# Moving 128 of 297 weight-splitting subtractions from VectorE to GpSimd in a two-block transformer kernel

## The chip, the cores and the metric
One core of a Trainium2 chip runs the whole program. The metric is device time in microseconds, the median of the runs. PE is TensorE (PEld its weight loads), DVE VectorE, ACT ScalarE, POOL GpSimd, SP SyncE, which here only issues DMAs.

## What is computed
Two transformer blocks, one after the other, on 256 positions of width 1024, in f32. The first has four branches (a spatial gate, gated linear attention, banded attention, a causal depthwise convolution), gates on them, an output projection, a feed-forward part with squared relu, and a gated embedding. The second has modulation by a vector `c`, an mLSTM and an attention branch, and a gated feed-forward part. Cut to what matters:

```
proj = einsum('bsd,dk->bsk', rms_norm(h, norm1_g), w_in)
y_a, y_b, y_c, y_d = gating(...), gla(...), attention(...), conv(...)
merged = sum over n of sigmoid(xn @ w_gate[n] + b_gate[n]) * (y_n @ w_branch[n])
h = h + merged @ w_out
h = h + square(relu(rms_norm(h) @ w_ff1)) @ w_ff2
h = h + sigmoid(rms_norm(h) @ w_ple_gate + b) * (p @ w_ple)
... second block: w_in_2, p_moba_2, p_mlstm_2, w_out_2, w_gate_2, w_up_2, w_down_2
out = rms_norm(x, normf_g)
```

## The kernel before
All weights together are one stream of 2384 tiles of 128 by 128 values. It is cut into 298 slabs of 8 tiles, 128 x 1024 values each, in the order in which the projections use them (`NAMES`: cg, ca, v, u, ... ff1, ff2, ple, pg, mq0, ... dn). A product in f32 is made from three faster products: each operand is split into a high part, rounded to the type fp32r, and a low part, what is left. PE then adds low x high, high x low and high x high in a PSUM bank (L867, L869, L870; the second letter pair names the weights, `whi` and `wlo`). When the weights are 512 columns wide as moving operand, the same stands in L841 to L843.

Each slab goes through four engines:
- SP loads it into `raw`, a ring of 5 (`load_slab`). It may overwrite a place once both parts of the slab five back are made.
- ACT makes `whi` (`high_part`, L1679), a ring of 4. It waits until PE has left the slab four back.
- DVE makes `wlo = raw - whi` (`low_part`, L900), also a ring of 4, and waits for the same and for `whi`.
- PE waits for both parts at the first tile of the slab.

The order is written by hand. `EVENTS` lists, for each projection, the slabs and the pairs of output banks in turn. Every engine walks through that list: at slab event n PE has finished slab n in program order, SP loads slab n+7, ACT splits n+4, DVE subtracts for n+3. Between these stand the pieces of side work. `STEPS` says after which slab event each piece of a task comes: `conv` (the depthwise convolution, taps on DVE, L970 and L973), `sg`, `gla`, `att`, `ada` (a product of a vector with a 1024 x 6144 matrix, whose rows DVE sums in `aacc`, L1189 and L1192), `xa`, `xb`, `x4` (the split of the normalized activations into `Ahi` and `Alo`) and others. Each engine runs its own list strictly in order, so a piece that waits holds up the low parts written behind it.

The activations are split too. `split_x` (DVE, L928 or L930, and L921) makes a tile t of 128 x 256, ACT rounds it, DVE subtracts, with four buffers `hv` for t. It runs at the very start (to `Yhi`, `Ylo`) and in `xa`. `split_shifted` (L948, L941) does it for `xb` and `x4`, where a shift is added as well.

POOL only fills constants and zeroes some borders. At the end (`after("dn")`) DVE multiplies the eight tiles of H with the reciprocal root (L1631), and SP stores them in four pairs.

Of the kernel before, what the change touches and what calls it, by code (L numbers as in the profile page):

```python
# [6 lines left out]
F32 = mybir.dt.float32  # L7
# [10 lines left out]
NRAW = 5  # L18
NHL = 4
# [176 lines left out]
def build(nc, A, out):  # L196
# [9 lines left out]
    with ctx:  # L206
# [126 lines left out]
        def col(name, i=0, p=slice(0, 128)):  # L333
            return cols[p, COFF[name] + i:COFF[name] + i + 1]
# [20 lines left out]
        g1_in, cols_in, mats_in, bc1_in, sgw_in, wa2_in, tb_in, pos_in, pT_in, bc2_in, stored = signals(  # L355
            "g1 cols_l mats_l bc1_l sgw_l wa2_l tb_l pos_l pT_l bc2_l stored")

        hi, lo_v, mm, drained_s, drained_v = signals("hi lo_v mm drained_s drained_v")

        sq, added, summed, root, rstd = signals("sq added summed root rstd")  # L360
        ones_v, pad_g, sgm_g, tbm_g, mpad_g = signals("ones_v pad_g sgm_g tbm_g mpad_g")

        xh_m, xh_s, xh_v = signals("xh_m xh_s xh_v")
        xa_m, xa_s, xa_v = signals("xa_m xa_s xa_v")
        xb_m, xb_s, xb_v = signals("xb_m xb_s xb_v")
        x4_m, x4_s, x4_v = signals("x4_m x4_s x4_v")
        ga_m, ga_s, ga_v = signals("gain_m gain_s gain_v")
# [13 lines left out]
        shift_s, shift_v, mqk_v, mqk_s = signals("shift_s shift_v mqk_v mqk_s")  # L381
        fin_v, fin_s, ifg_v, ifg_s, ifg_pe = signals("fin_v fin_s ifg_v ifg_s ifg_pe")
        ml_v, ml_s, ml_pe, rope_v, rope_pe = signals("ml_v ml_s ml_pe rope_v rope_pe")
        mo_s, gab_s, merge2_v, merge2_s = signals("mo_s gab_s merge2_v merge2_s")
        zg_v, zg_s, fg_s, out_v = signals("zg_v zg_s fg_s out_v")

        def landed(s):
            return raw_in[s % NRAW].at(s)

        def low(s):  # L390
            return lo_v.at(s)

        def drained(name, p):
            return (drained_s if drained_s.has(name, p) else drained_v).at(name, p)
# [1 line left out]
        def sync_program(sp):  # L396
            w = Waiting(sp)

            def load_slab(s):
                if s >= NRAW:  # L400
                    w.wait_ge(*hi.at(s - NRAW))
                    w.wait_ge(*low(s - NRAW))
                sp.dma_start(raw[:, s % NRAW, :], A["stream"][s]).then_inc(*raw_in[s % NRAW].up(s, by=16))

            def fetch(n):
                if n < 48:
                    if n >= 3:
# [24 lines left out]
            sp.dma_start(mats[:, :], A["mats"]).then_inc(*mats_in.up("in", by=16))  # L432
            for s in range(3, 7):
                load_slab(s)

            for name in NAMES:
                if name == "gq":
                    sp.dma_start(TB[:, :, :], A["TB"]).then_inc(*tb_in.up("in", by=16))
                if name == "ff1":
                    w.wait_ge(*mm.at("wo", 3))  # L440
                    sp.dma_start(posi, A["pos"]).then_inc(*pos_in.up("in", by=16))
                    sp.dma_start(pT, A["pT"]).then_inc(*pT_in.up("in", by=16))
                if name == "mq0":
                    w.wait_ge(*mm.at("pg", 3))
                    w.wait_ge(*added.at("A", 3))
                    sp.dma_start(bc2[:, :], A["bc2"]).then_inc(*bc2_in.up("in", by=16))
                for what, n in EVENTS[name]:
                    if what == "pair":
                        continue
                    for s in ((7, 8) if n == 1 else (n + 7,)):  # L450
                        if n >= 1 and n == int(n) and s < NS:
                            load_slab(int(s))
                    for task in steps.get(n, ()):
                        if task in tasks:
                            next(tasks[task], None)
                    if n == 7:
                        sp.dma_start(bc1[:, :], A["bc1"]).then_inc(*bc1_in.up("in", by=16))
                        sp.dma_start(sgw[:, :, :], A["sgw"]).then_inc(*sgw_in.up("in", by=16))
                        sp.dma_start(wa2[:, :], A["wa2"]).then_inc(*wa2_in.up("in", by=16))

            for p in range(4):
                w.wait_ge(*out_v.at(p))
                sp.dma_start(out[:, 2 * p:2 * p + 2, :], H[:, 2 * p:2 * p + 2, :]).then_inc(*stored.up(p, by=16))
            w.wait_ge(*stored.at(3))

        def tensor_program(pe):
# [261 lines left out]
            def ready(name, k):  # L728
                if name in ("cg", "ca"):
                    w.wait_ge(*xh_s.at(k))  # L730
                    w.wait_ge(*xh_v.at(k))
                    return Yhi[1 + k // 4][:, k % 4, :], Ylo[1 + k // 4][:, k % 4, :]
                if name == "br0":
                    w.wait_ge(*sg_s.at("hi", k // 2))
# [156 lines left out]
        def vector_program(v):  # L891
            w = Waiting(v)

            def low_part(s):
                if s >= NS:
                    return
                w.wait_ge(*hi.at(s))
                if s >= NHL:
                    w.wait_ge(*mm.at("slab", s - NHL))
                v.tensor_tensor(wlo[:, s % NHL, :], raw[:, s % NRAW, :], whi[:, s % NHL, :].bitcast(F32),  # L900
                                ALU.subtract).then_inc(*lo_v.up(s))
# [12 lines left out]
                w.wait_ge(*root.at(tag))  # L914
                v.reciprocal(dst, std).then_inc(*rstd.up(tag))  # L915

            def split_x(gain, rb, m_, s_, v_, hi_, lo_):

                def rest(k):
                    w.wait_ge(*s_.at(k))  # L920
                    v.tensor_tensor(lo_(k), hv[k % 4], hi_(k).bitcast(F32), ALU.subtract).then_inc(*v_.up(k))  # L921

                for k in range(8):
                    if k >= 4:
                        w.wait_ge(*v_.at(k - 4))
# [673 lines left out]
            def after(name):  # L1599
# [70 lines left out]
        def scalar_program(a):  # L1670
# [458 lines left out]

        def gpsimd_program(g):  # L2130
            w = Waiting(g)
            g.memset(ypad[:, :, 0:30], 0.0).then_inc(*pad_g.up("set"))
            w.wait_ge(*pad_g.at("set"))
            w.wait_ge(*sgw_in.at("in"))
            g.memset(sgw[64:128, :, 0:64], 0.0).then_inc(*sgm_g.up("set"))
            w.wait_ge(*sgm_g.at("set"))
            w.wait_ge(*tb_in.at("in"))
            g.memset(TB[0:64, :, 64:128], NEG).then_inc(*tbm_g.up("first"))
            w.wait_ge(*tbm_g.at("first"))
            g.memset(TB[0:64, :, 320:384], NEG).then_inc(*tbm_g.up("set"))  # L2140
            w.wait_ge(*tbm_g.at("set"))
            w.wait_ge(*mm.at("pg", 3))
            w.wait_ge(*added.at("A", 3))
            g.memset(mpad[:, :, 0:3], 0.0).then_inc(*mpad_g.up("set"))
# [131 lines left out]
```

## Time and profile before

| | us |
|---|---|
| median of 3 runs | 980.49 (980.21 to 981.08) |
| the profiled run | 980.21 |
| its span | 978.9 |
| PE busy | 924.2 (94%) |
| PE weight loads busy | 892.8 (91%) |
| DVE busy | 745.7 (76%) |
| ACT busy | 551.5 (56%) |
| POOL busy | 1.9 |
| moved by DMA | 188.8 MB, mean 193 GB/s |

The page gives busy time by engine for the whole span. The views by stretch give it for pieces of the span, and a piece in which one engine is busy nearly all the time is bound by it. The view of waits lists who stood idle for whom, and the chain that ended last leads back from the last instruction through whatever released it. PE's matmuls overlap, each lasts about 0.28 us in the records while the next one starts after about 0.12 us, so for PE the idle time says more than the busy time.

### The profile page before, as it was taken

To read this page: it belongs to the slowest core of one execution; us is meant where nothing else is said; L and a number is where in the kernel's file an instruction comes from. 1 tells how busy PE (TensorE), PEld (TensorE's weight loads), DVE (VectorE), ACT (ScalarE), POOL (GpSimd) and SP (SyncE) were. 2 spreads that over 40 slices of the span, in tenths; PEclk is the share of its full clock that TensorE was granted. 3 is DMA by queue.
4 is the path that set the end of the run, shared out by engine and by line. 5 is a ranking of instruction groups with operands and counts; after the bars stand their busy time and mean duration, and the time that the engine had idled before them with its cause. 6 is when DMAs were issued, how large, how long until landed. Compare 5 with 4: busy or idle time off the path is not lost.

```text
span 978.9 us, 18386 instructions
## 1 busy us (share of the span) xinstructions
PE 924.2 (94%) x7342; PEld 892.8 (91%) x7342; DVE 745.7 (76%) x1199; ACT 551.5 (56%) x789; POOL 1.9 (0%) x9
## 2 busy tenths in 40 slices
PE   5999998999999999999999779999999989999995
PEld 5998987899999999999999779989989989999995
DVE  6899989677566799988887789987667885555543
ACT  6565445667644676654444458658584564444442
POOL 0000000000000000000000000000000000000000
PEclk9999999999999999999999999999999999999998
DMA  6765534454464699988883345445344545555541
GB/s 241 230 186 207 162 126 151 130 194 149 154 208 134 211 346 331 393 315 319 314 301 115 111 158 172 151 148 157 128 132 154 187 154 193 196 196 192 183 141 44
DMA packets 52820, 188.77 MB, mean 193 GB/s; under 512 B 6000, under 2 KB 6784, under 8 KB 52608
## 3 DMA queue, kind: packets, MB, share of 16 engines
q1 hardware_dynamic: 52736, 187.60, 56.9%
q8 instruction: 59, 0.97, 0.4%
q14 instruction: 25, 0.20, 0.1%
HBM read 186.53 MB, written 1.05 MB: 192 GB/s over the span
## 4 chain that ended last, share of the span: by engine, by line
PE 64%; DVE 24%; ACT 7%; issue 4%; DMA 1%; SPq 0%; DVEq 0%; ACTq 0%
PE bank L867 20%; PE bank L870 19%; PE bank L869 19%; DVE wlo L900 8%; DVE cv L973 3%; ACT whi L1679 1%; DVE mqk L1250 1%; DVE nrm L915 1%; DVE scr L1084 1%; DVE t L948 1%; DVE Alo L941 1%; ACT L1687 0%; DMA araw<-in_ada 0%; DMA raw<-in_stream 0%; PE bank L608 0%
## 5 line engine op out<-in xcount | busy, mean ns | idle before, releaser
L900 DVE TENSOR_TENSOR wlo<-raw,whi 128x1024 fp32r<-128x1024 f32 x297 | 358.1, 1221 | 56.9 <-ACT whi L1679 56.4
L867 PE MATMUL bank<-Alo,whi 128*128 128x256 f32 x1312 | 373.1, 284 | 13.4 <-DVE wlo L900 9.0
L1679 ACT ACTIVATE whi<-raw 128x1024 fp32r<-128x1024 f32 x297 | 308.6, 1053 | 122.8 <-PE bank L870 112.5
L869 PE MATMUL bank<-Ahi,wlo 128*128 128x256 f32 x1312 | 367.2, 280 | 0.0
L870 PE MATMUL bank<-Ahi,whi 128*128 128x256 f32 x1312 | 366.8, 280 | 0.0
L867 PEld LDWEIGHTS bank<-Alo,whi 128*128 128x128 f32 x1312 | 247.3, 188 | 19.8 <-issue 17.5
L869 PEld LDWEIGHTS bank<-Ahi,wlo 128*128 128x128 f32 x1312 | 247.4, 189 | 0.7 <-issue 0.2
L870 PEld LDWEIGHTS bank<-Ahi,whi 128*128 128x128 f32 x1312 | 247.4, 189 | 0.0
L867 PE MATMUL bank<-Ylo,whi 128*128 128x256 f32 x256 | 76.1, 297 | 12.5 <-DVE wlo L1644 5.7
L870 PE MATMUL bank<-Fhi,whi 128*128 128x256 f32 (+1 forms) x288 | 81.5, 283 | 0.0
L869 PE MATMUL bank<-Fhi,wlo 128*128 128x256 f32 (+1 forms) x288 | 80.8, 281 | 0.0
L869 PE MATMUL bank<-Yhi,wlo 128*128 128x256 f32 x256 | 74.5, 291 | 0.0
L870 PE MATMUL bank<-Yhi,whi 128*128 128x256 f32 x256 | 74.4, 291 | 0.0
L867 PE MATMUL bank<-Flo,whi 128*128 128x256 f32 x256 | 72.7, 284 | 0.0
L867 PEld LDWEIGHTS bank<-Ylo,whi 128*128 128x128 f32 x256 | 50.7, 198 | 14.1 <-ACT Yhi L1692 7.3
L1192 DVE SCALAR_TENSOR_TENSOR aacc<-araw,csil,aacc 128x1024 f32<-128x1024 f32 x42 | 53.8, 1281 | 3.1 <-DMA araw<-in_ada 3.0
L869 PEld LDWEIGHTS bank<-Fhi,wlo 128*128 128x128 f32 x288 | 54.7, 190 | 0.0
L870 PEld LDWEIGHTS bank<-Fhi,whi 128*128 128x128 f32 x288 | 53.9, 187 | 0.0
L869 PEld LDWEIGHTS bank<-Yhi,wlo 128*128 128x128 f32 x256 | 51.0, 199 | 0.1
L870 PEld LDWEIGHTS bank<-Yhi,whi 128*128 128x128 f32 x256 | 50.8, 198 | 0.0
L973 DVE SCALAR_TENSOR_TENSOR cv<-ypad,cols,cv 128x256 f32<-128x256 f32 x120 | 50.7, 482 | 0.0
L870 PE MATMUL bank<-Uhi,whi 128*128 128x256 f32 x176 | 49.8, 283 | 0.0
(369 smaller groups left out, 1405.5 us busy)
## 6 DMA issues: line engine op xcount, KB each, us to landing
raw<-in_stream SPq DMA_DIRECT2D x297, 512.0 KB, 4.3
araw<-in_ada SPq DMA_DIRECT2D x48, 512.0 KB, 6.4
TB<-in_TB SPq DMA_DIRECT2D x1, 1536.0 KB, 7.4
H<-in_xT SPq DMA_DIRECT2D x4, 256.0 KB, 4.3
out<-H SPq DMA_DIRECT2D x4, 256.0 KB, 2.2
bc<-in_bc SPq DMA_DIRECT2D x1, 896.0 KB, 6.0
raw<-in_stream SPq DMA_DIRECT2D x4, 128.0 KB, 3.3
mats<-in_mats SPq DMA_DIRECT2D x1, 449.0 KB, 7.6
```

The costliest lines, as they stand in the source:

```text
L867: pe.matmul(os[j], wh, xl, start=k == 0 and (wide or j == 0), stop=False, skip_group_check=not wide)
L869: pe.matmul(os[j], wl, xh, start=False, stop=False, skip_group_check=not wide)
L870: i = pe.matmul(os[j], wh, xh, start=False, stop=k == K - 1 if wide else last, skip_group_check=not wide)
L900: v.tensor_tensor(wlo[:, s % NHL, :], raw[:, s % NRAW, :], whi[:, s % NHL, :].bitcast(F32), ALU.subtract).then_inc(*lo_v.up(s))
L915: v.reciprocal(dst, std).then_inc(*rstd.up(tag))
L941: v.scalar_tensor_tensor(out=Alo[:, k, :], in0=hv[k % 4], scalar=shift(k), in1=Ahi[:, k, :].bitcast(F32), op0=ALU.add, op1=ALU.subtract).t ...
L948: v.scalar_tensor_tensor(out=hv[k % 4], in0=H[:, k, :], scalar=gain(k), in1=rb, op0=ALU.mult, op1=ALU.mult).then_inc(*m_.up(k))
L973: v.scalar_tensor_tensor(out=o, in0=y, scalar=c, in1=o, op0=ALU.mult, op1=ALU.add).then_inc(*conv_v.up("tap", j, ct))
L1084: v.reciprocal(s, s).then_inc(*gla_v.up("r", hf))
L1192: v.scalar_tensor_tensor(out=o, in0=araw[:, i, :], scalar=csil[:, k:k + 1], in1=o, op0=ALU.mult, op1=ALU.add).then_inc(*ada_v.up(n))
L1250: v.scalar_tensor_tensor(out=o, in0=y, scalar=col("c2w", 4 * ct + c), in1=o, op0=ALU.mult, op1=ALU.add).then_inc(*mqk_v.up(p, c, j))
L1679: a.activation(whi[:, s % NHL, :], raw[:, s % NRAW, :], ACT.Copy).then_inc(*hi.up(s))
```

## The change
A set `POOL_LO` of slab numbers is added. For a slab in it the low part is made by POOL, with the same subtraction, in a new `low_part` of POOL's program, and a semaphore `lo_g` tells SP and PE of it; DVE's `low_part` leaves those slabs out. POOL walks through the same `EVENTS`, so its low parts stand in the same program order. The set has 128 of the slabs: the odd ones from 3 to 109, those that leave 2 when divided by 3 from 110 on, and some more, so that 166 to 177 and 235 to 239 are all in it.

In `split_x` of the start and of `xa`, POOL makes the low parts of the odd k, and DVE's tiles wait for that where they reuse a buffer. At the end POOL multiplies tiles 1, 3 and 5 of H. POOL's memsets of `sgw`, `TB` and `mpad` move to places between its low parts.

```diff
+POOL_LO = ({s for s in range(3, n_slabs()) if (s % 2 if s < 110 else s % 3 == 2)}
+           | {166, 168, 169, 171, 172, 174, 175, 177, 235, 237, 238})
...
         def low(s):
-            return lo_v.at(s)
+            return (lo_g if s in POOL_LO else lo_v).at(s)
...
             for p in range(4):
                 w.wait_ge(*out_v.at(p))
+                if p < 3:
+                    w.wait_ge(*out_g.at(p))
                 sp.dma_start(out[:, 2 * p:2 * p + 2, :], H[:, 2 * p:2 * p + 2, :]).then_inc(*stored.up(p, by=16))
...
             def low_part(s):
-                if s >= NS:
+                if s in POOL_LO or s >= NS:
                     return
...
+            def split_x(gain, rb, m_, s_, v_, g_, hi_, lo_):
                 def rest(k):
+                    if g_ and k % 2:
+                        return
...
                     if k >= 4:
-                        w.wait_ge(*v_.at(k - 4))
+                        w.wait_ge(*s_.at(k - 4))
+                        w.wait_ge(*(g_ if g_ and k % 2 else v_).at(k - 4))
...
-                        for k in (2 * p, 2 * p + 1):
+                        for k in ((2 * p, 2 * p + 1) if p == 3 else (2 * p,)):
                             i = v.tensor_tensor(H[:, k, :], H[:, k, :], rbc, ALU.mult)
...
         def gpsimd_program(g):
             w = Waiting(g)
+
+            def low_part(s):
+                if s not in POOL_LO or s >= NS:
+                    return
+                w.wait_ge(*hi.at(s))
+                if s >= NHL:
+                    w.wait_ge(*mm.at("slab", s - NHL))
+                g.tensor_tensor(wlo[:, s % NHL, :], raw[:, s % NRAW, :], whi[:, s % NHL, :].bitcast(F32),
+                                ALU.subtract).then_inc(*lo_g.up(s))
...
+            for name in NAMES:
+                if name == "mq0":
+                    w.wait_ge(*mm.at("pg", 3))
+                    w.wait_ge(*added.at("A", 3))
+                    g.memset(mpad[:, :, 0:3], 0.0).then_inc(*mpad_g.up("set"))
+                for what, n in EVENTS[name]:
+                    if what == "pair":
+                        continue
+                    if n == int(n) and n >= 1:
+                        for s in ((3, 4) if n == 1 else (int(n) + 3,)):
+                            low_part(s)
+                    for task in steps.get(n, ()):
+                        if task in tasks:
+                            next(tasks[task], None)
...
+            w.wait_ge(*rstd.at("r5"))
+            for p in range(3):
+                k = 2 * p + 1
+                w.wait_ge(*fg_s.at(p))
+                g.tensor_tensor(H[:, k, :], H[:, k, :], rbc, ALU.mult).then_inc(*out_g.up(p))
```

The two orders on DVE where the taps begin, in the projection v. `wlo` is the low part of a slab, `cv` the convolution's accumulator, `stat` and `merged` belong to the spatial gate. Before:

```order
L900 TENSOR_TENSOR wlo<-raw,whi 128x1024
L973 SCALAR_TENSOR_TENSOR cv<-ypad,cols,cv 128x256 x3
L1005 TENSOR_SCALAR merged<-merged,stat 128x512
L900 TENSOR_TENSOR wlo<-raw,whi 128x1024
L973 SCALAR_TENSOR_TENSOR cv<-ypad,cols,cv 128x256 x3
```

Now:

```order
L905 TENSOR_TENSOR wlo<-raw,whi 128x1024
L982 SCALAR_TENSOR_TENSOR cv<-ypad,cols,cv 128x256 x3
L1014 TENSOR_SCALAR merged<-merged,stat 128x512
L1008 TENSOR_REDUCE stat<-merged 128x1
L1010 TENSOR_SCALAR stat<-stat 128x1
L982 SCALAR_TENSOR_TENSOR cv<-ypad,cols,cv 128x256 x3
L1014 TENSOR_SCALAR merged<-merged,stat 128x512
L905 TENSOR_TENSOR wlo<-raw,whi 128x1024
```

Six taps stand between two low parts of DVE where three stood.

The two orders on DVE in task `xb`, at the projection mq0, where PE waits for `Alo`. `t` is the scaled tile, `mod` the shift. Before:

```order
L948 SCALAR_TENSOR_TENSOR t_0<-H,modg,nrm 128x256 x2
L941 SCALAR_TENSOR_TENSOR Alo<-t_0,mod,Ahi 128x256
L900 TENSOR_TENSOR wlo<-raw,whi 128x1024
L948 SCALAR_TENSOR_TENSOR t_1<-H,modg,nrm 128x256
L941 SCALAR_TENSOR_TENSOR Alo<-t_0,mod,Ahi 128x256
L948 SCALAR_TENSOR_TENSOR t_1<-H,modg,nrm 128x256
L941 SCALAR_TENSOR_TENSOR Alo<-t_1,mod,Ahi 128x256
L900 TENSOR_TENSOR wlo<-raw,whi 128x1024
```

Now:

```order
L957 SCALAR_TENSOR_TENSOR t_0<-H,modg,nrm 128x256 x2
L950 SCALAR_TENSOR_TENSOR Alo<-t_0,mod,Ahi 128x256
L957 SCALAR_TENSOR_TENSOR t_1<-H,modg,nrm 128x256
L950 SCALAR_TENSOR_TENSOR Alo<-t_0,mod,Ahi 128x256
L957 SCALAR_TENSOR_TENSOR t_1<-H,modg,nrm 128x256
```

The low parts have left the burst, and its own instructions stand in the same order as before.

POOL's queue after its start, with the low parts of the first split and of `xa` among those of the weights:

```order
L2156 TENSOR_TENSOR Ylo<-t_1,Yhi 128x256
L2149 TENSOR_TENSOR wlo<-raw,whi 128x1024 x3
L2156 TENSOR_TENSOR Alo<-t_0,Ahi 128x256
L2149 TENSOR_TENSOR wlo<-raw,whi 128x1024
L2156 TENSOR_TENSOR Alo<-t_1,Ahi 128x256
L2156 TENSOR_TENSOR Alo<-t_0,Ahi 128x256
L2156 TENSOR_TENSOR Alo<-t_1,Ahi 128x256
L2149 TENSOR_TENSOR wlo<-raw,whi 128x1024 x2
L2182 MEMSET sgw 64x4x64
L2149 TENSOR_TENSOR wlo<-raw,whi 128x1024 x15
L2187 MEMSET TB 64x8x64
```

Everything but the memsets is new there.

## Rows read from the trace of the kernel before
**Rows 1.** Busy by stretch: us, PE, PEld, DVE, ACT, POOL, PEclk, DMA, GB/s; whole span.
```profile
12.00:47.00 35.00, 30.87 (x201) 29.21 (x201) 27.76 (x47) 21.46 (x30) 0.01 (x1) 0.95 0.68 236
47.00:94.00 47.00, 45.30 (x308) 41.12 (x307) 44.91 (x84) 27.50 (x37) 0.30 (x1) 1.00 0.56 179
...
133.00:172.00 39.00, 35.05 (x232) 31.54 (x231) 37.67 (x65) 18.78 (x26) 0.00 (x0) 0.96 0.48 151
172.00:351.00 179.00, 174.69 (x1452) 169.39 (x1451) 122.97 (x195) 114.34 (x176) 0.00 (x0) 1.00 0.55 178
351.00:520.00 169.00, 168.12 (x1420) 167.83 (x1419) 150.15 (x167) 90.01 (x110) 0.00 (x0) 1.00 0.88 324
520.00:620.00 100.00, 86.64 (x646) 81.90 (x644) 86.70 (x162) 62.23 (x89) 0.13 (x1) 0.98 0.45 140
...
744.00:800.00 56.00, 51.05 (x414) 49.80 (x412) 47.80 (x84) 31.47 (x46) 0.00 (x0) 1.00 0.46 152
800.00:968.00 168.00, 167.20 (x1416) 167.02 (x1416) 86.88 (x91) 74.01 (x85) 0.00 (x0) 1.00 0.52 170
...
sum 979.00, PE 924.19 PEld 892.85 DVE 745.71 ACT 551.51 POOL 1.89; mean PE 71.09 PEld 68.68 DVE 57.36 ACT 42.42 POOL 0.15
```
**Rows 2.** The chain that ended last, shares by line.
```profile
PE bank L867 20%; PE bank L870 19%; PE bank L869 19%; DVE wlo L900 8%; DVE cv L973 3%; ACT whi L1679 1%; DVE mqk L1250 1%; DVE nrm L915 1%; DVE scr L1084 1%; DVE t L948 1%; DVE Alo L941 1%; ACT L1687 0%; DMA araw<-in_ada 0%; DMA raw<-in_stream 0%; PE bank L608 0%
```
**Rows 3.** Waits of PE: total us, times, longest.
```profile
PE bank L867 <- DVE wlo L900: 15.6, 13, 2.9
```
**Rows 4.** Costliest groups: busy us, mean ns, idle before, releaser.
```profile
L900 DVE TENSOR_TENSOR wlo<-raw,whi 128x1024 fp32r<-128x1024 f32 x297 | 358.1, 1221 | 56.9 <-ACT whi L1679 56.4
...
L1679 ACT ACTIVATE whi<-raw 128x1024 fp32r<-128x1024 f32 x297 | 308.6, 1053 | 122.8 <-PE bank L870 112.5
```
**Rows 5.** POOL's groups by shape: busy us, mean ns, idle before.
```profile
L2138 POOL MEMSET TB<- 64x512 f32 x1 | 0.5, 524 | 49.7 <-DMA TB<-in_TB 49.7
...
L2135 POOL MEMSET sgw<- 64x256 f32 x1 | 0.3, 310 | 46.1 <-DMA sgw<-in_sgw 46.1
```
**Rows 6.** Timeline of the start, DVE, then PE: start us, us, instruction.
```profile
10.27 0.35 DVE L928 TENSOR_SCALAR t<-H,cols 128x256 f32<-128x256 f32 x1
10.53 0.42 DVE L921 TENSOR_TENSOR Ylo<-t,Yhi 128x256 fp32r<-128x256 f32 x1
...
12.69 1.23 DVE L900 TENSOR_TENSOR wlo<-raw,whi 128x1024 fp32r<-128x1024 f32 x1 [0.57 <-ACT whi L1679]
...
14.06 0.55 PE L867 MATMUL bank<-Ylo,whi 128*128 128x256 f32 x1 [1.22 <-DVE wlo L900]
```
**Rows 7.** Timeline of DVE in the burst of task xb.
```profile
575.65 1.16 DVE L900 TENSOR_TENSOR wlo<-raw,whi 128x1024 fp32r<-128x1024 f32 x1
...
580.90 1.22 DVE L900 TENSOR_TENSOR wlo<-raw,whi 128x1024 fp32r<-128x1024 f32 x1
...
585.88 0.75 DVE L1454 TENSOR_TENSOR mpad<-bank,nrm 128x256 f32<-128x256 f32 x2
```
**Rows 8.** Waits of PE in 520 to 620 us.
```profile
PE bank L867 <- DVE wlo L900: 6.0, 3, 2.7
```
**Rows 9.** Timeline of DVE at the end.
```profile
973.83 2.77 DVE L1631 TENSOR_TENSOR H<-H,nrm 128x256 f32<-128x256 f32 x8
```
**Rows 10.** Timeline around 97 us, DVE, then POOL.
```profile
97.44 1.27 DVE L973 SCALAR_TENSOR_TENSOR cv<-ypad,cols,cv 128x256 f32<-128x256 f32 x3
...
97.01 0.52 POOL L2138 MEMSET TB<- 64x512 f32 x1 [49.71 <-DMA TB<-in_TB]
```
**Rows 11.** Low parts L900 by stretch: us, DVE busy (count), PEclk, DMA, GB/s.
```profile
47.00:94.00 47.00, 17.09 (x15) 1.00 0.56 179
...
133.00:172.00 39.00, 14.68 (x12) 0.96 0.48 151
...
351.00:520.00 169.00, 72.72 (x60) 1.00 0.88 324
520.00:620.00 100.00, 32.64 (x27) 0.98 0.45 140
```

More of the change, by code:

```diff
@@ L356, in build @@
             "g1 cols_l mats_l bc1_l sgw_l wa2_l tb_l pos_l pT_l bc2_l stored")
-        hi, lo_v, mm, drained_s, drained_v = signals("hi lo_v mm drained_s drained_v")
+        hi, lo_v, lo_g, mm, drained_s, drained_v = signals("hi lo_v lo_g mm drained_s drained_v")
         sq, added, summed, root, rstd = signals("sq added summed root rstd")
         ones_v, pad_g, sgm_g, tbm_g, mpad_g = signals("ones_v pad_g sgm_g tbm_g mpad_g")
-        xh_m, xh_s, xh_v = signals("xh_m xh_s xh_v")
-        xa_m, xa_s, xa_v = signals("xa_m xa_s xa_v")
+        xh_m, xh_s, xh_v, xh_g = signals("xh_m xh_s xh_v xh_g")
+        xa_m, xa_s, xa_v, xa_g = signals("xa_m xa_s xa_v xa_g")
         xb_m, xb_s, xb_v = signals("xb_m xb_s xb_v")
@@ L383, in build @@
         ml_v, ml_s, ml_pe, rope_v, rope_pe = signals("ml_v ml_s ml_pe rope_v rope_pe")
-        mo_s, gab_s, merge2_v, merge2_s = signals("mo_s gab_s merge2_v merge2_s")
+        mo_s, gab_s, merge2_v, merge2_s, out_g = signals("mo_s gab_s merge2_v merge2_s out_g")
         zg_v, zg_s, fg_s, out_v = signals("zg_v zg_s fg_s out_v")
@@ L730, in ready @@
                     w.wait_ge(*xh_s.at(k))
-                    w.wait_ge(*xh_v.at(k))
+                    w.wait_ge(*(xh_g if k % 2 else xh_v).at(k))
                     return Yhi[1 + k // 4][:, k % 4, :], Ylo[1 + k // 4][:, k % 4, :]
@@ L801, in ready @@
                     w.wait_ge(*xa_s.at(k))
-                    w.wait_ge(*xa_v.at(k))
+                    w.wait_ge(*(xa_g if k % 2 else xa_v).at(k))
                 return Ahi[:, k, :], Alo[:, k, :]
@@ L957, in xa @@
             def xa():
-                yield from split_x(lambda k: col("n1g", k), rbc, xa_m, xa_s, xa_v,
+                yield from split_x(lambda k: col("n1g", k), rbc, xa_m, xa_s, xa_v, xa_g,
                                    lambda k: Ahi[:, k, :], lambda k: Alo[:, k, :])
@@ L1636, in vector_program @@
             w.wait_ge(*g1_in.at("in"))
-            for p, _ in enumerate(split_x(lambda k: col("n1g", k), None, xh_m, xh_s, xh_v,
+            for p, _ in enumerate(split_x(lambda k: col("n1g", k), None, xh_m, xh_s, xh_v, xh_g,
                                           lambda k: Yhi[1 + k // 4][:, k % 4, :],
@@ L2103, in scalar_program @@
             high_part(1)
-            w.wait_ge(*xh_v.at(7))
+            w.wait_ge(*xh_v.at(6))
+            w.wait_ge(*xh_g.at(7))
             for p in range(4):
@@ L2131, in gpsimd_program @@
             w = Waiting(g)
-            g.memset(ypad[:, :, 0:30], 0.0).then_inc(*pad_g.up("set"))
[L2133 to L2144, printed above, removed]
+            def low_part(s):
[6 more added lines that the diff above has]
+                                ALU.subtract).then_inc(*lo_g.up(s))
@@ new lines, in split_x @@
+            def split_x(s_, g_, hi_, lo_):
+                yield
+                for k in range(1, 8, 2):
+                    w.wait_ge(*s_.at(k))
+                    g.tensor_tensor(lo_(k), hv[k % 4], hi_(k).bitcast(F32), ALU.subtract).then_inc(*g_.up(k))
+                    yield
+            tasks = {"xa": split_x(xa_s, xa_g, lambda k: Ahi[:, k, :], lambda k: Alo[:, k, :])}
+            g.memset(ypad[:, :, 0:30], 0.0).then_inc(*pad_g.up("set"))
+            for _ in split_x(xh_s, xh_g, lambda k: Yhi[1 + k // 4][:, k % 4, :],
+                             lambda k: Ylo[1 + k // 4][:, k % 4, :]):
+                pass
@@ new lines, in gpsimd_program @@
+            for name in NAMES:
[12 more added lines that the diff above has]
+                            next(tasks[task], None)
+                if name == "v":
+                    w.wait_ge(*sgw_in.at("in"))
+                    w.wait_ge(*lo_g.at(13))
+                    g.memset(sgw[64:128, :, 0:64], 0.0).then_inc(*sgm_g.up("set"))
+                    w.wait_ge(*sgm_g.at("set"))
+                if name == "av":
+                    w.wait_ge(*tb_in.at("in"))
+                    w.wait_ge(*lo_g.at(43))
+                    g.memset(TB[0:64, :, 64:128], NEG).then_inc(*tbm_g.up("first"))
+                    w.wait_ge(*tbm_g.at("first"))
+                    g.memset(TB[0:64, :, 320:384], NEG).then_inc(*tbm_g.up("set"))
+                    w.wait_ge(*tbm_g.at("set"))
```

1 line of the change is left out of this document (removed).

## Prediction
> **What bounds the kernel now.** I read the page's engine shares first, then stretches cut at the kernel's phases, then the chain and PE's waits. The reader should see one engine that is almost never idle. Over the whole span PE is busy for 924.2 of 979 us, so no help for its suppliers can give back more than the 54.8 us in which it is not [rows 1]. In two long stretches PE is simply full: 0.9 us idle in 351 to 520, 0.8 in 800 to 968 [rows 1]; the latter gives the pace, 168 us for 1416 matmuls = 0.119 us each, 24 to a slab, so 2.85 us per slab. No change to DVE can help there. PE's idle time gathers in few places: 4.1 us in 12 to 47, 1.7 in 47 to 94, 3.9 in 133 to 172, 4.3 in 172 to 351, 13.4 in 520 to 620, 4.9 in 744 to 800 [rows 1]. That is 32 us; the rest of the idle time is mostly the two ends of the program.
>
> DVE is the engine that PE waits for. It is busy 44.9 of 47 us in 47 to 94, 37.7 of 39 in 133 to 172, 86.7 of 100 in 520 to 620 [rows 1], and its low part of the weights, L900, makes 8% of the chain that ended last, more than any line off PE [rows 2]. PE's largest wait for a named releaser is for that line, 15.6 us in 13 places [rows 3], and it is DVE's largest group, 297 times 1.22 us [rows 4]. A removed low part frees these 1.22 us.
>
> **The change part by part.** It moves 128 of the 297 low parts from DVE to POOL: every odd slab from 3 to 109, every third from 110, all of 166 to 177 and of 235 to 239. That takes 128 x 1.22 = 156 us off DVE, most of it where PE is full already and it is worth nothing. PE needs low(s) only when it reaches slab s. ACT writes hi(s) as soon as PE has left slab s-4, so three slab times of 2.85 us, 8.6 us, stand between them, less ACT's 1.05 us [rows 4].
>
> What one such subtraction costs on POOL no row shows. The nearest rows are POOL's memsets: 524 ns for 512 columns and 310 ns for 256, 0.84 ns a column and 0.1 us fixed [rows 5]. If reads hid behind the write, 1024 columns would take 0.95 us; if two reads and a write each took that pace one after another, 2.7 us. I take 2.7, the dear end, since POOL is nowhere shown to overlap them. Even so it is under the 2.85 us of one slab, so POOL keeps up with the runs of consecutive slabs, and 1.05 + 2.7 us fits in 8.6. It would also need 5.7 us a piece, beyond every row here, before the half-rate stretches starved. The raw buffer is freed later by up to 1.5 us; SP's queue waits for that in order, with the loads behind it, and in 351 to 520, where the DMA engines are 88% busy [rows 1], that is the place where it could cost. I put 1 us there (0 to 4). The Trainium skill (GPSIMD Engine Reference, Performance versus the Vector engine) has POOL at 1.96 times DVE for this kind of subtraction, an estimate of 2.4 us for 1.22; the sum would be the same.
>
> Where PE stands idle, I take of the idle time what the moved work can reach.
> Head, 0 to 47: in the first split the odd Ylo go to POOL. DVE's cycle there is 0.60 us a tile (10.27, 0.35 us, then 10.53, 0.42), and PE's wait ends with slab 1's low part at 14.06 us, released by L900 started at 12.69 [rows 6]. Three odd subtractions of some 0.33 us (0.60 less the 0.26 from 10.27 to 10.53) go from ahead of it: 1.0 us. POOL's own tile of 256 columns costs 0.1 + 3 x 0.21 = 0.7 us in place of 0.42, beside DVE, and the last of them is out of the way before the slab's. From the 4.1 us idle in 12 to 47 I take another 1.5. Head: -2.5 (0 to -5).
> 47 to 351: seven or eight low parts go from 47 to 94 and six from 133 to 172 (half of 15 and of 12 [rows 11]), some 16 us freed where PE idles 5.6 us; once DVE is that much ahead PE's own work is next late. In 172 to 351 DVE has slack and part of PE's 4.3 us belongs to chains with ACT. I take -6.5 of the 9.9 us in these three idle figures (0 to -9).
> 520 to 620: the burst that builds Alo, from 575.65 to 585.88, holds three L900, the first at 575.65 and the last at 580.90, 3.6 of its 10.2 us [rows 7], and all three now are POOL's. PE waits 6.0 us for L900 in this stretch [rows 8]. The other 7 of the 13.4 us are root, reciprocal and reduction chains that stay. I take -6 (-2 to -9).
> 744 to 800: the same burst again, with three low parts in it; PE idles 4.9 us. I take -2.5 (0 to -4).
> Tail: the last eight products take 2.77 us on DVE, 0.35 apart [rows 9]. Five remain, 1.7 us; POOL's three take some 2.1, so the third output pair comes last and 0.7 us is saved. I take -0.7 (+0.5 to -1).
> The waits that SP and POOL gain are short, except the wait of the mpad memset on `added A`: it now holds up POOL's low part of slab 174 and all behind it. The last square is added before the burst begins, so I cost it at nothing; if it came some 5 us later PE would wait for slab 174.
>
> Sum: -2.5 - 6.5 - 6 - 2.5 - 0.7 = -18.2, +1 for late loads = -17. The profiled run took 980.2 us, 1.3 over its span, and is 0.3 below the median of 980.5; 980.2 - 17 = 963.
>
> **The rivals.** *POOL's reads hold DVE up.* The subtraction reads two tiles of SBUF, as do most DVE instructions here (L900 itself, the taps, the ada sums). If the two engines can't read at once, a moved low part does not free 1.22 us but costs 2.7 - 1.22 = 1.5 us of DVE's time wherever DVE has such work at that moment. For it speaks nothing in the rows, and against it only half a row: DVE's taps at 97.44 ran three in 1.27 us, no longer than elsewhere, beside a memset begun at 97.01 [rows 10], but a memset reads nothing. The price: in 47 to 94 and 133 to 172 DVE is busy 82.6 of 86 us with 15 + 12 low parts [rows 1, 11], so +13 x 1.5 = 20 us, 16 over; in 351 to 520 150 of 169 us with 60, a third moved: +30, 11 over; in 520 to 620 86.7 of 100 with 27, some 17 moved: +26, 12 over. With 5 more in 744 to 800 that is 44 us if nothing of it falls in DVE's idle time or beside instructions on PSUM. Half of that, +22, is my figure: 1002, up to 1025. It decides from the point where DVE's load with the surcharge passes the stretch, which is so in all four. The Trainium skill states this mechanism (SBUF — State Buffer, Who interferes with whom): a DVE instruction with two SBUF inputs contends with a GpSimd instruction that reads SBUF, and the loser waits for the whole instruction. By it the sum is this rival's; no run here shows it yet.
> *Nothing moves.* The low part is last to arrive, but root, reciprocal, ACT and the residual are right behind it, PE's gaps stay, and the lower DVE load is given back by longer POOL latencies: 978 to 982.
> *POOL is late.* A POOL subtraction slower than 2.85 us makes PE wait in the runs of consecutive slabs: at 4 us, 12 + 5 slabs x 1.15 = +20, which eats the gain of both bursts: 980 to 1000. The change would then still hold in the half-rate stretches.
> *The change is not what it says:* its queue order leaves nothing to doubt, POOL has 128 such instructions and DVE 128 fewer.
>
> **How the numbers follow.** Forecast 963, its own range 948 to 976: chance 0.55. POOL against DVE: 0.32 (a tenth of which, where the overlap is good, still ends faster). POOL late: 0.05. Nothing moves: 0.08. The measurement tells about 0.2% (2 us) from no change, so faster 0.58, same 0.08, slower 0.34. The range has to reach into the first rival: 947 to 1008 leaves out some 0.12 above and 0.05 below.
>
> **What would show it.** POOL: 128 subtractions, at 2.0 to 2.7 us each. DVE busy down by 150 us to some 595 and L900's mean still 1.22: a mean well above that, or three taps above 1.27 us, is the first rival. PE's wait for the low part in 520 to 620 down from 6.0 to under 2. Slab pace in 800 to 968 unchanged. If POOL's mean is above 2.85 us and PE waits for POOL's wlo in 560 to 600, POOL is late. It would be wrong altogether if DVE's instructions grow by as much as was taken off.

## The result
The changed kernel takes 1024.59 us (1022.48 to 1026.39) against 980.79 beside it: a ratio of 1.045, interval 1.043 to 1.047. It is 44 us slower, where the forecast was 17 us faster. The time lies at the upper end of the first rival (1002, up to 1025), in which POOL's reads hold DVE up.

The page of the changed kernel, parts 1 and 4: busy us by engine, and the chain that ended last.

```profile
PE 939.3 (92%) x7342; PEld 902.1 (88%) x7342; DVE 754.4 (74%) x1060; ACT 550.3 (54%) x789; POOL 353.0 (35%) x148
...
PE 53%; DVE 33%; ACT 7%; issue 5%; DMA 1%; POOL 0%; DVEq 0%; SPq 0%; ACTq 0%
PE bank L872 16%; PE bank L875 16%; PE bank L874 16%; DVE wlo L905 6%; DVE cv L982 5%; ACT whi L1688 2%; DVE aacc L1201 2%; DVE mqk L1259 1%; DVE Alo L950 1%; DVE nrm L920 1%; DVE t L957 1%; DVE H L1559 1%; DVE scr L1093 1%; DVE Flo L1535 1%; DMA araw<-in_ada 1%
```

The line to read first is DVE's. It has 139 instructions fewer and is busy for 754.4 us, 9 more than the 745.7 of before. POOL is busy for 353. PE has the same 7342 matmuls, is busy for 15 us more and not busy for 82.7 us of its span of 1022.0, where it was 54.8 [rows 1].

The costliest groups of the page, the low parts first on POOL, then on DVE (compare [rows 4]), and DVE's sums in task ada and its taps.

```profile
L2149 POOL TENSOR_TENSOR wlo<-raw,whi 128x1024 fp32r<-128x1024 f32 x128 | 342.6, 2680 | 625.0 <-ACT whi L1688 614.9
...
L905 DVE TENSOR_TENSOR wlo<-raw,whi 128x1024 fp32r<-128x1024 f32 x169 | 233.3, 1386 | 59.1 <-ACT whi L1688 58.9
...
L1201 DVE SCALAR_TENSOR_TENSOR aacc<-araw,csil,aacc 128x1024 f32<-128x1024 f32 x42 | 79.7, 1904 | 4.1 <-DMA araw<-in_ada 4.1
...
L982 DVE SCALAR_TENSOR_TENSOR cv<-ypad,cols,cv 128x256 f32<-128x256 f32 x120 | 79.1, 720 | 0.0
```

The last two in the kernel before:

```profile
L1192 DVE SCALAR_TENSOR_TENSOR aacc<-araw,csil,aacc 128x1024 f32<-128x1024 f32 x42 | 53.8, 1281 | 3.1 <-DMA araw<-in_ada 3.0
L973 DVE SCALAR_TENSOR_TENSOR cv<-ypad,cols,cv 128x256 f32<-128x256 f32 x120 | 50.7, 482 | 0.0
```

POOL's price is near what was assumed, 2.68 us against 2.7. But DVE's own instructions, same shapes and same operands, have grown on the mean: L905 from 1221 to 1386 ns [rows 4], the taps from 482 to 720, the sums of ada from 1281 to 1904.

How they grew is told by the view of one line, which gives least, median and greatest duration: the changed kernel's L1201, then the same line before.

```profile
L1201 DVE SCALAR_TENSOR_TENSOR aacc<-araw,csil,aacc x42: 1270/1275/3431, 388.2 to 537.7; 128x1024 f32<-128x1024 f32 x42
```
```profile
L1192 DVE SCALAR_TENSOR_TENSOR aacc<-araw,csil,aacc x42: 1277/1280/1287, 362.9 to 507.0; 128x1024 f32<-128x1024 f32 x42
```

The median has not moved. Some take up to 2.15 us more, and the others what they took before. The timeline at such a place, changed kernel, DVE, then POOL:

```profile
384.59 2.90 DVE L1198 TENSOR_SCALAR aacc<-araw,csil 128x1024 f32<-128x1024 f32 x1
387.42 0.68 DVE L1535 TENSOR_TENSOR Flo<-t,Fhi 128x512 fp32r<-128x512 f32 x1
388.02 0.28 DVE L1171 TENSOR_SCALAR ple<-ple 128x256 f32<-128x256 f32 x1
388.22 3.42 DVE L1201 SCALAR_TENSOR_TENSOR aacc<-araw,csil,aacc 128x1024 f32<-128x1024 f32 x1
```
```profile
384.36 2.59 POOL L2149 TENSOR_TENSOR wlo<-raw,whi 128x1024 fp32r<-128x1024 f32 x1 [7.20 <-ACT whi L1688]
388.07 2.49 POOL L2149 TENSOR_TENSOR wlo<-raw,whi 128x1024 fp32r<-128x1024 f32 x1 [1.12 <-ACT whi L1688]
```

POOL's subtraction runs from 388.07 to 390.56. DVE's sum is issued at 388.22 and ends at 391.64, that is 1.08 us after POOL. Of its usual 1.28 us, 1.08 lie behind POOL's end: it waited for nearly all of POOL's instruction. The wait is recorded as duration, so no list of waits shows it. DVE's 2.90 us for L1198 (L1189 before, where it took 0.75) end 0.54 us after POOL in the same way.

### The profile page after: what moved, and what is told of

The parts are those of the page before. It is cut to its first block, busy times and chain, and to the rows that moved or that the text cites. A ratio compares the mean times of both kernels' runs of the same rounds, so it can differ in the third digit from the quotient of the medians.

```text
span 1022.0 us, 18435 instructions
## 1 busy us (share of the span) xinstructions
PE 939.3 (92%) x7342; PEld 902.1 (88%) x7342; DVE 754.4 (74%) x1060; ACT 550.3 (54%) x789; POOL 353.0 (35%) x148
## 4 chain that ended last, share of the span: by engine, by line
PE 53%; DVE 33%; ACT 7%; issue 5%; DMA 1%; POOL 0%; DVEq 0%; SPq 0%; ACTq 0%
PE bank L872 16%; PE bank L875 16%; PE bank L874 16%; DVE wlo L905 6%; DVE cv L982 5%; ACT whi L1688 2%; DVE aacc L1201 2%; DVE mqk L1259 1%; DVE Alo L950 1%; DVE nrm L920 1%; DVE t L957 1%; DVE H L1559 1%; DVE scr L1093 1%; DVE Flo L1535 1%; DMA araw<-in_ada 1%
## 5 line engine op out<-in xcount | busy, mean ns | idle before, releaser
L2149 POOL TENSOR_TENSOR wlo<-raw,whi 128x1024 fp32r<-128x1024 f32 x128 | 342.6, 2680 | 625.0 <-ACT whi L1688 614.9
L905 DVE TENSOR_TENSOR wlo<-raw,whi 128x1024 fp32r<-128x1024 f32 x169 | 233.3, 1386 | 59.1 <-ACT whi L1688 58.9
L1201 DVE SCALAR_TENSOR_TENSOR aacc<-araw,csil,aacc 128x1024 f32<-128x1024 f32 x42 | 79.7, 1904 | 4.1 <-DMA araw<-in_ada 4.1
L982 DVE SCALAR_TENSOR_TENSOR cv<-ypad,cols,cv 128x256 f32<-128x256 f32 x120 | 79.1, 720 | 0.0
```

The lines of the kernel that those rows point to most:

```text
L982: v.scalar_tensor_tensor(out=o, in0=y, scalar=c, in1=o, op0=ALU.mult, op1=ALU.add).then_inc(*conv_v.up("tap", j, ct))
L1201: v.scalar_tensor_tensor(out=o, in0=araw[:, i, :], scalar=csil[:, k:k + 1], in1=o, op0=ALU.mult, op1=ALU.add).then_inc(*ada_v.up(n))
L2149: g.tensor_tensor(wlo[:, s % NHL, :], raw[:, s % NRAW, :], whi[:, s % NHL, :].bitcast(F32), ALU.subtract).then_inc(*lo_g.up(s))
```

## The experiments
Two theories stood against each other. A: while POOL reads SBUF, many of DVE's instructions, those with two inputs in SBUF above all, are held up, as if both engines shared one way to it. B: POOL's result is late, and PE waits for it. For B spoke that PE now waits for POOL by name; PE's waits in the changed kernel:

```profile
PE bank L872 <- DVE wlo L905: 13.0, 14, 2.4
PE bank L872 <- POOL wlo L2149: 12.2, 5, 3.8
PE bank L846 <- DVE wlo L905: 6.1, 3, 4.4
```

**Which part of the change.** In e1 only the weights' low parts stay on POOL; in e2 they are all back on DVE and only the odd tiles of the splits and three products at the end stay. (Where POOL no longer makes the low parts of slabs 13 and 43, in e2, e8 and e9, its memsets of `sgw` and `TB` wait for another signal.)

```diff
 (e1, from the changed kernel)
-                yield from split_x(lambda k: col("n1g", k), rbc, xa_m, xa_s, xa_v, xa_g,
+                yield from split_x(lambda k: col("n1g", k), rbc, xa_m, xa_s, xa_v, None,
...
-            tasks = {"xa": split_x(xa_s, xa_g, lambda k: Ahi[:, k, :], lambda k: Alo[:, k, :])}
+            tasks = {}
...
 (e2, from the changed kernel)
+POOL_LO = set()
```

> The change with only its weight part: POOL makes the 128 low parts of weights, DVE makes all the tiles of the first split and of xa again and all eight products at the end. Theory A, DVE's instructions are held up while POOL reads SBUF: nearly all of the 44 us remain, 1015 to 1024 us, L905 and the taps keep means above those of before, and only the start gets back 1 to 3 us. Theory B, the loss is POOL's latency (PE waits for POOL's low parts): also 1015 to 1024, but DVE's instructions would have the lengths of before.

> The change without its weight part: the set of slabs is empty, POOL makes only the odd tiles of the two splits and three products at the end. Both theories: the 44 us are gone, 980 to 986 us. A says rather 982 to 986, because in the first split DVE's tile products waited for POOL's subtraction in the changed kernel (1.05 to 1.15 us for two in place of 0.61); B says 980 or a little under.

e1 took 1022.19 us, ratio 1.042 (1.041 to 1.044). e2 took 983.73, ratio 1.003 (1.002 to 1.004). So the weights are nearly the whole of it, as both theories had it, and the tiles lose 3 us instead of winning. What happens to the tiles is seen in the changed kernel's timeline at the start:

```profile
4.00 0.62 DVE L937 TENSOR_SCALAR t<-H,cols 128x256 f32<-128x256 f32 x2 [3.00 <-DMA cols<-in_cols]
...
9.44 1.15 DVE L937 TENSOR_SCALAR t<-H,cols 128x256 f32<-128x256 f32 x2
10.81 0.43 DVE L929 TENSOR_TENSOR Ylo<-t,Yhi 128x256 fp32r<-128x256 f32 x1 [0.22 <-ACT Yhi L1701]
11.15 1.15 DVE L937 TENSOR_SCALAR t<-H,cols 128x256 f32<-128x256 f32 x2
```
```profile
9.45 0.73 POOL L2156 TENSOR_TENSOR Ylo<-t,Yhi 128x256 fp32r<-128x256 f32 x1 [0.98 <-ACT Yhi L1701]
11.16 0.73 POOL L2156 TENSOR_TENSOR Ylo<-t,Yhi 128x256 fp32r<-128x256 f32 x1 [0.98 <-ACT Yhi L1701]
```

Two products take 1.15 us beside POOL's subtraction and 0.62 without it. A pair of tiles takes 1.71 us (9.44 to 11.15), in place of two cycles of 0.60.

With the weights' low parts alone on POOL, in e1, DVE is as busy as before, though it has 128 instructions fewer:

```profile
PE 941.6 (92%) x7342; PEld 906.6 (89%) x7342; DVE 747.9 (73%) x1071; ACT 550.4 (54%) x789; POOL 343.1 (34%) x137
```

**Reads, writes or lateness.** e3 and e4 leave all low parts on DVE, as before. POOL works beside, at the same 128 slabs and behind the same waits, on a spare tile; nobody waits for it. In e3 it only writes, in e4 it reads too.

```diff
 (both, in POOL's program of the kernel before, where low_part stands in the change)
+                w.wait_ge(*hi.at(s))
+                if s >= NHL:
+                    w.wait_ge(*mm.at("slab", s - NHL))
...
 (e3)
+                for q in range(9):
...
+                    i = g.memset(spare[:, :], 0.0)
...
 (e4)
+                for q in range(4):
...
+                    i = g.tensor_tensor(spare[:, :], mats[:, 0:240], mats[:, 256:496], ALU.subtract)
```

> The kernel before, DVE makes all low parts. POOL, at the same 128 slabs and with the same waits, only writes: nine memsets of 128 x 240, about 2.7 us together, to a spare tile that nobody needs. Theory A in its narrow form (POOL's reads hold DVE up): 979 to 983 us, DVE's lengths as before. In its wide form (any access of POOL to SBUF): over 1020 us. Theory B: 980.

> As e3, but POOL reads: four subtractions of 128 x 240 from a constant tile into the spare tile at each of the 128 slabs, about 2.9 us together. Nobody waits for them and DVE is relieved of nothing. Theory A: slower than the changed kernel or like it, 1020 to 1070 us, because DVE still has its 358 us of low parts and is held up 128 times. Theory B, POOL's latency: 980, since no one waits for POOL. It is the run that decides between the two.

e3 took 980.04 us, ratio 0.999 (0.998 to 1.000), with POOL busy 347 us on these writes. e4 took 1078.04, ratio 1.099 (1.097 to 1.101). This decides between the two as the main cause. In e4 no other engine waits for POOL, in its trace neither, so B gives 980; the kernel lost 97 us, more than in the change. That is a little over A's 1070. The same group in e3, then DVE's and POOL's in e4:

```profile
L905 DVE TENSOR_TENSOR wlo<-raw,whi 128x1024 fp32r<-128x1024 f32 x297 | 357.9, 1219 | 58.5 <-ACT whi L1684 58.0 <-PE bank L875 0.3
```
```profile
L905 DVE TENSOR_TENSOR wlo<-raw,whi 128x1024 fp32r<-128x1024 f32 x297 | 408.6, 1392 | 38.6 <-ACT whi L1684 38.0 <-issue 0.3
...
L920 DVE RECIPROCAL nrm<-nrm 128x256 f32<-128x256 f32 x6 | 10.5, 1750 | 7.6 <-ACT nrm L1692 7.6
...
L1446 DVE TENSOR_TENSOR gates<-bank,gates 128x512 f32<-128x512 f32 x12 | 8.2, 684 | 11.5 <-ACT gates L2061 11.5
...
L2152 POOL TENSOR_TENSOR spare<-mats 128x240 f32<-128x240 f32 x512 | 550.5, 1075 | 499.3 <-ACT whi L1684 461.5 <-POOL spare L2152 3.9 <-PE bank L875 3.6
```

e3's low part has its old length beside 347 us of writes. In e4 it grows, while DVE's reciprocal and its product with an operand from PSUM keep theirs (1752 and 688 ns before). POOL waits too: its subtraction of 240 columns took 1.08 us on the mean, where 256 took 0.73 at the start of the changed kernel.

e10 is e4 with one input, a copy in place of the subtraction.

```diff
-                    i = g.tensor_tensor(spare[:, :], mats[:, 0:240], mats[:, 256:496], ALU.subtract)
+                    i = g.tensor_copy(spare[:, :], mats[:, 0:240])
```

> As e4, but POOL reads one tile in place of two: four copies of 128 x 240 at each of the 128 slabs, DVE relieved of nothing, nobody waits for POOL. Theory A in the form that any read of POOL holds DVE up for the time of POOL's instruction: slower than before in proportion to POOL's busy time, which for one input should be half to two thirds of that in e4: 1020 to 1050 us. If only a POOL instruction with two inputs does it: 979 to 983.

It took 999.48 us against 982.21 beside it, ratio 1.019 (1.016 to 1.022). It is slower, though the interval lies on both sides of 2%, and it is under the 1020 expected. So one input of POOL's is enough. But the copies cost 17 us where the subtractions cost 97, less than in proportion to their time (POOL busy 370 against 551 us). A part of the reason stands in the traces. Least, median and greatest duration of DVE's low part and of POOL's instruction, e4 and then e10:

```profile
L905 DVE TENSOR_TENSOR wlo<-raw,whi x297: 1161/1221/1775, 12.7 to 1056.0; 128x1024 fp32r<-128x1024 f32 x149
L2152 POOL TENSOR_TENSOR spare<-mats x512: 687/771/4253, 17.9 to 1058.6; 128x240 f32<-128x240 f32 x171
```
```profile
L905 DVE TENSOR_TENSOR wlo<-raw,whi x297: 1161/1220/1408, 13.6 to 977.3; 128x1024 fp32r<-128x1024 f32 x149
L2152 POOL COPY spare<-mats x512: 383/461/2582, 18.8 to 978.9; 128x240 f32<-128x240 f32 x171
```

The longest hold of a low part is 0.55 us beside subtractions of 0.77 and 0.19 beside copies of 0.46; in the changed kernel it was 2.2 beside 2.5 (L905's longest took 3.43). Each time it is POOL's median less 0.2 to 0.3 us, so short POOL instructions hold up less than in proportion. How much of the rest falls into DVE's idle time was not tried.

**How long one hold is.** e5 cuts each of POOL's low parts in four.

```diff
-                g.tensor_tensor(wlo[:, s % NHL, :], raw[:, s % NRAW, :], whi[:, s % NHL, :].bitcast(F32),
-                                ALU.subtract).then_inc(*lo_g.up(s))
+                for q in range(4):
+                    c = slice(q * 256, q * 256 + 256)
+                    i = g.tensor_tensor(wlo[:, s % NHL, c], raw[:, s % NRAW, c], whi[:, s % NHL, c].bitcast(F32),
+                                        ALU.subtract)
+                i.then_inc(*lo_g.up(s))
```

> The changed kernel, but each of POOL's 128 low parts is written as four subtractions of 128 x 256, with one signal after the last. Theory A says that a DVE instruction which needs the shared way waits for the whole POOL instruction that runs: now at most 0.7 us a time in place of 2.5, and POOL in turn waits for DVE between its quarters. If the sum of what is held counts, the time stays (1015 to 1030 us); if the length of one hold counts (a short DVE tap behind a long POOL read), it falls to 1000 to 1015. POOL's own low part gets longer, 2.9 us or more, so a theory of POOL's latency says slower than 1024.

It took 1013.31 us, ratio 1.032 (1.031 to 1.034), 11 us less than the changed kernel and inside the 1000 to 1015 for short holds, near their upper end. Its groups:

```profile
L2151 POOL TENSOR_TENSOR wlo<-raw,whi 128x256 fp32r<-128x256 f32 x512 | 469.1, 947 | 493.1 <-ACT whi L1688 492.8
L905 DVE TENSOR_TENSOR wlo<-raw,whi 128x1024 fp32r<-128x1024 f32 x169 | 223.6, 1327 | 70.1 <-ACT whi L1688 69.9
...
L1201 DVE SCALAR_TENSOR_TENSOR aacc<-araw,csil,aacc 128x1024 f32<-128x1024 f32 x42 | 64.1, 1531 | 10.8 <-DMA araw<-in_ada 10.7
```

A low part takes POOL 4 x 0.95 = 3.8 us now instead of 2.7, and still the kernel is faster. This speaks against lateness a second time. One hold is shorter now, at most 0.6 us for the sums of ada (1837 ns against 1272 unheld), but more of them are held: 22 of 42, where it was 14.

**What the relief is worth.** In e6 POOL writes zeros in place of the low parts of its 128 slabs; that part of the product is left out of the computation. DVE is relieved as in e1, but POOL reads nothing.

```diff
-                g.tensor_tensor(wlo[:, s % NHL, :], raw[:, s % NRAW, :], whi[:, s % NHL, :].bitcast(F32),
-                                ALU.subtract).then_inc(*lo_g.up(s))
+                g.memset(wlo[:, s % NHL, :].bitcast(F32), 0.0).then_inc(*lo_g.up(s))
```

> The weight part of the change, with DVE relieved of the 128 low parts as in e1, but POOL writes zeros in their place instead of subtracting: it reads nothing and takes some 1 us. So the low parts of those slabs are left out of the computation. It shows what the relief of DVE alone is worth. The prediction's terms without head and tail say 964 to 966 us (-15), and up to 953; if root, reciprocal and ACT stand right behind the low part (the rival in which nothing moves), 976 to 981.

It took 948.44 us, ratio 0.967 (0.965 to 0.968): 33 us faster, twice the 15 to 17 that I had summed and below the 953 given as the lowest. Its page, part 1, and its low part on DVE:

```profile
PE 916.7 (97%) x7342; PEld 889.6 (94%) x7342; DVE 606.4 (64%) x1071; ACT 551.2 (58%) x789; POOL 124.3 (13%) x137
...
L903 DVE TENSOR_TENSOR wlo<-raw,whi 128x1024 fp32r<-128x1024 f32 x169 | 206.0, 1222 | 94.0 <-ACT whi L1686 93.9
```

DVE is relieved of 745.7 - 606.4 = 139 us, 1.09 per low part. e1 has the same DVE instructions and is busy on DVE for 747.9 us, so POOL's reads put 141.5 us back, 1.1 us per POOL instruction. On the whole DVE gained nothing. This run takes away POOL's reads and shortens POOL's instruction at once, from 2.68 to 0.96 us; that the reads are what counts is shown by e4 and e10.

**Where.** e7 leaves the first 54 of the 128 slabs on POOL, e8 the 19 from slab 240 on.

```diff
 (e7, from e1)
+POOL_LO = {s for s in range(3, 110) if s % 2}
 (e8, from e1)
+POOL_LO = {s for s in range(240, n_slabs()) if s % 3 == 2}
```

> e1 with POOL's set cut to the odd slabs from 3 to 109: 54 of the 128 low parts, in the stretch with the taps of the convolution. Theory A, with 1.3 us of DVE time lost for each net of nothing gained: the loss follows how full DVE is there; the working of the rival said 16 us over in 47 to 94 and 133 to 172, so 995 to 1008 us, half of the whole loss or more.

> e1 with POOL's set cut to every third slab from 240 on: 19 low parts, where DVE is busy only half of the time and PE is full. Theory A: DVE is still held up, but its idle time covers it, 979 to 983 us. If a POOL low part costs something by itself even there (its latency towards PE or towards the ring of raw slabs): 984 or more.

e7 took 1006.97 us, ratio 1.025 (1.023 to 1.027); e8 took 981.11, ratio 1.000 (0.999 to 1.002). Both are inside theory A's ranges, and e8 shows no price that a POOL low part has by itself where PE is full. The following table is counted out in the traces: the start of ACT's high part of slab n, less the same in the kernel before, in us.

| slab | before, at | changed | e1 | e6 | e7 |
|---|---|---|---|---|---|
| 12 | 45.2 | -0.2 | +0.8 | -4.6 | +0.9 |
| 55 | 196.8 | +20.6 | +18.3 | -12.8 | +21.2 |
| 110 | 365.8 | +25.3 | +23.0 | -16.5 | +26.2 |
| 160 | 506.4 | +30.5 | +28.1 | -16.6 | +27.4 |
| 200 | 654.7 | +38.3 | +35.8 | -27.0 | +27.4 |
| 240 | 798.4 | +44.2 | +41.9 | -30.8 | +27.2 |
| 297 | 956.3 | +42.5 | +41.4 | -32.5 | +27.2 |

Half of the loss comes between slabs 12 and 55, where 22 of 43 low parts had moved and DVE has the taps. From 240 on nothing more is lost, though 19 low parts are on POOL: DVE was busy 86.9 of 168 us there [rows 1] and its idle time takes the holds.

**Ten low parts in DVE's gaps.** e9 gives POOL only ten slabs, chosen in the trace of before: where DVE, for 2.5 us from the end of ACT's high part on, is idle, in a reciprocal or reduction, or on operands from PSUM.

```diff
 (from e1)
+POOL_LO = {4, 36, 51, 162, 163, 182, 183, 198, 211, 213}
```

> The weight part of the change with only ten slabs in POOL's set (4, 36, 51, 162, 163, 182, 183, 198, 211, 213), those for which the trace of the kernel before shows DVE, for 2.5 us after ACT's high part is made, idle, in a reciprocal, in a reduction or on operands from PSUM, and DVE's low part stands near PE's need. Theory A: nothing of DVE's is held up there, so the relief counts: 2 to 5 us faster, 976 to 979. If the timing does not hold (DVE's queue moves with the change and meets POOL after all), 980 to 983.

It took 979.03 us against 982.21 beside it, ratio 0.997 (0.996 to 0.999). That is far under 2%, so for practice the same, but the interval leaves out no change, and the sign is the one that the theory gives. The timing held: in its trace none of DVE's 287 low parts took over 1.23 us, and POOL's ten took 2.38 to 2.41.

## Why the prediction was wrong
What held. PE and DVE were the engines to look at. POOL's price was near, 2.68 us against 2.7. The late loads were small, as priced: in 351 to 520 us ACT waits 0.7 us, once, for a raw slab. The first rival named the mechanism, the instructions (taps, ada, L900) and the signs (a mean of L900 well above 1.22). The forecast's own sign of being wrong altogether came true: DVE's instructions grew by more than was taken off, and it is busy 754 us, not 595.

That the rival's 44 us and the measured 44 are the same number is in part luck. It had 16 us up to 172 us, 11 in 351 to 520, 12 in 520 to 620 and 5 in 744 to 800. By the table the changed kernel loses 21 us from slab 12 to 55, 5 from 55 to 110 where the rival had nothing, 5 from 110 to 160, 8 from 160 to 200 and 6 from 200 to 240. The sum is right because the first stretch was too low and the middle ones too high.

What failed, in order of weight.
- **The step that took a moved low part as 1.22 us freed.** In the sum, POOL's work had a length but no price for DVE. The only row for it was a memset beside taps [rows 10], and I gave the mechanism 0.32. e3 shows how little that row could tell: 347 us of writes cost nothing at all. The Trainium skill (SBUF — State Buffer, Who interferes with whom) says that a DVE instruction with two SBUF inputs contends with a GpSimd instruction that reads SBUF, and not with one that only writes. The runs agree with that rule: e3 at 0.999, e4 at 1.099, and the sum of task ada that ended 1.08 us after POOL. The row and the rule did not contradict each other, and I weighed them as if they did.
- **Half of the hold, "where it falls in idle time".** In the rival the 22 us should have been 44. Where DVE is full little of it falls into idle time: 22 low parts between slabs 12 and 55 cost 20.8 us, 0.95 each, two thirds of the 1.4 that POOL's 2.5 less the freed 1.09 would give.
- **The relief, -17, was undersized.** e6 measured -33. Head: -4.6 at slab 12 where I had -2.5 (e6 keeps the tiles on DVE, so all of it is weights' low parts). 47 to 351: -11.9 from slab 12 to 110 where I had -6.5. 520 to 620: -10.4 from slab 160 to 200 where I had -6. 744 to 800: -3.8 from 200 to 240 where I had -2.5. For 520 to 620 I had let 7 of the 13.4 idle us stay, as chains of root, reciprocal and reduction. In e6 PE idles only 3.4 us in about the same slabs:

```profile
520.00:600.00 80.00, 76.61 (x565) 73.18 (x564) 63.34 (x143) 56.17 (x82) 14.34 (x16) 0.96 0.50 162
```

I had also capped the terms with PE's recorded idle time. But over the whole program PE's idle time fell by 25 us (54.7 to 29.6) and its busy time by 7.5 (924.2 to 916.7) with the same matmuls: part of its waiting is recorded as busy, and the granted clock rose a little, from 0.990 to 0.993.
- **Head and tail.** The tiles cost 3 us (e2) where I had -1.0 and -0.7. At the start even the one-input product L937 is held, 1.15 against 0.62 us for two. At the end five products on DVE take 3.36 us beside POOL's three, more than all eight took before [rows 9]:

```profile
1016.34 3.36 DVE L1640 TENSOR_TENSOR H<-H,nrm 128x256 f32<-128x256 f32 x5
```
```profile
1016.39 2.70 POOL L2195 TENSOR_TENSOR H<-H,nrm 128x256 f32<-128x256 f32 x3 [16.06 <-DVE nrm L920]
```

- **The 8.6 us between high part and PE.** They weren't there in 520 to 620, where the gain of 6 us should have come. Slab 168's high part ends at 574.76 us, POOL's low part at 577.20, and PE, idle for 1.57 us by then, starts on it at 577.34. PE's three waits for POOL in this stretch sum to 5.8 us, in place of 6.0 for DVE's low parts before [rows 8]:

```profile
PE bank L872 <- POOL wlo L2149: 5.8, 3, 2.8
```

So POOL's lateness eats the gain there. The two longest others that PE's list puts down to POOL (2.6 us, to 614.46, and 3.8, to 831.90) end 0.2 us after DVE's Alo is done, at 614.24 and 831.69, which is later than POOL's low part. So the 12.2 us of the list are too many for lateness. How much of the 41 us of e1 it is was not separated; e5, with longer low parts and less time, speaks against most of it.
- **The wait of the mpad memset for the last square, put at nothing.** POOL stands in it for 6.9 us, to 604.15, while slab 174's high part has been ready since 601.35. Then it makes four low parts in a row, to 613.96, and the last three of them meet the burst of task xb, whose products are held. POOL, then DVE, changed kernel:

```profile
604.15 0.13 POOL L2169 MEMSET mpad<- 128x24 f32 x1 [6.86 <-DVE nrm L914]
604.23 9.73 POOL L2149 TENSOR_TENSOR wlo<-raw,whi 128x1024 fp32r<-128x1024 f32 x4
```
```profile
608.20 3.56 DVE L957 SCALAR_TENSOR_TENSOR t<-H,modg,nrm 128x256 f32<-128x256 f32 x2
611.68 2.56 DVE L950 SCALAR_TENSOR_TENSOR Alo<-t,mod,Ahi 128x256 fp32r<-128x256 f32 x1
```

Before, the two took 0.87 and 0.48 us, so 4.8 us more at the place where 3.6 were to be freed. Two of the four high parts were made after 606 us, so a part of this would have come without the memset's wait too.

PE's granted clock was lower too: 0.974 of 2.4 GHz on the mean against 0.990. In 47 to 94 us it was 0.89, so PE ran a part of that stretch at the lower level of 1.2 GHz, and it was idle for 9 of the 47 us, where it had been for 1.7 at a full clock. The same matmuls keep PE busy 15 us longer over the whole program; how much of that is the clock was not separated. The stretch in the changed kernel, to be read with [rows 1]:

```profile
47.00:94.00 47.00, 37.87 (x232) 33.32 (x232) 43.79 (x64) 19.49 (x27) 17.23 (x8) 0.89 0.41 146
```

## What to carry to other kernels
Before moving elementwise work from DVE to POOL, count on DVE the instructions that read two SBUF tiles (and the fast one-input products), and where DVE is full of them reckon with holds of up to POOL's whole duration. Here a POOL instruction of 2.5 us freed 1.1 us of DVE, put 1.1 us back on the mean, and at most 2.2 at a time. Writes alone (e3's memsets) cost nothing beside DVE. Reads cost nothing where DVE was idle, in reciprocals or reductions, or had an operand in PSUM (e9). A held instruction shows as a long duration, with an unmoved median as long as fewer than half are held (in e5 the median of ada's sums rose to 1746 ns), and not in the list of waits.

## What had not been expected of the hardware
The hold goes both ways: POOL's 128 x 240 subtraction took 1.08 us on the mean in e4 and 0.77 in the median. And copies, with one input, cost the kernel 17 us where subtractions cost 97, at 370 and 551 us of POOL's time. One reason is that the longest hold was POOL's median less 0.2 to 0.3 us.
